# Expert results added into the output in place by the scatter, instead of scattered apart, fetched back and summed

## The edit

The expert rows are scattered straight into the output, with an add done by the DMA. For this, `h2` is stored to the output before the first scatter, and GpSimd waits for that store before its first round. Consecutive experts now come from the four groups in turn, so the two experts of a token are at least four places apart. `y_rows`, its zero fill, its fetch, the one-hot placement of the last two experts, and the final adds and stores are gone; the last two experts are scattered as the others. The index table has one column set instead of two.

```diff
-    y_rows = nc.dram_tensor("y_rows", [4 * SEQ, D // 2], F32).ap()
+    sum_rows = out[0].rearrange("t (h d) -> (t h) d", h=2)
...
-            for a in range(2 * SEQ // P):
-                sp.dma_start(y_rows[2 * P * a:2 * P * (a + 1), :].rearrange("(p h) d -> p (h d)", h=2),
-                             zero_rows[:, :]).then_inc(st_zero, 16)
...
+            def at_place(n):
+                return n % NG, n // NG
...
+            load_down(at_place(4), 4)
+            for i in range(NT):
+                sp.dma_start(out_rows[i], h2[:, i, :]).then_inc(st_out, 16)
...
             for b in range(ROWS):
-                sp.wait_ge(sca[b], 16 * MOVED)
-            for i in range(NT):
-                for k in range(2):
-                    r0 = 2 * (SEQ * k + P * i)
-                    sp.dma_start(yfin[:, i, k, :],
-                                 y_rows[r0:r0 + 2 * P, :].rearrange("(p h) d -> p (h d)", h=2)).then_inc(ld_y[i][k], 16)
-            for i in range(NT - 1):
-                sp.wait_ge(yf_ok, 2 * i + 2)
-                sp.dma_start(out_rows[i], h2[:, i, :]).then_inc(st_out, 16)
...
+                sp.wait_ge(sca[b], 16 * MOVES[b])
...
                 pool.indirect_dma_start(
-                    out=y_rows, out_offset=bass.IndirectOffsetOnAxis(ap=ixs[b][:, 0:1], axis=0),
-                    in_=ye[b][:, :], in_offset=None,
-                    bounds_check=last_result, oob_is_err=False).then_inc(sca[b], 16)
+                    out=sum_rows, out_offset=bass.IndirectOffsetOnAxis(ap=ixs[b][:, 0:1], axis=0),
+                    in_=ye[b][:, :], in_offset=None, compute_op=ALU.add,
+                    bounds_check=last_row, oob_is_err=False).then_inc(sca[b], 16)
...
             pool.sem_inc(chain_g, ROWS)
+            pool.wait_ge(st_out, 16 * NT)
             round_(0, 0, first=True)
             with pool.Fori(1, ROUNDS - 1) as r:
                 round_(r, r * RING)
             last_round(0, 0)
+            left_rows(0, 0)
...
-                pk = pick[:, 2 * i0:2 * i1, :].rearrange("p (i k) (g e) -> p i k g e", k=2, g=NG)
+                pk = pick[:, 2 * i0:2 * i1, :].rearrange("p (i k) (e g) -> p i k g e", k=2, g=NG)
...
-            for s in range(LEFT):
-                for i in range(NT):
-                    ins = ts(put[s][:, P * i:P * (i + 1)], cst[:, C_TOK:C_END], float(2 * P * i), left_row[:, s:s + 1],
-                             ALU.add, ALU.is_equal)
...
+            round_(ROUNDS, ROUNDS * RING, n=LEFT)
             pe.wait_ge(cnt_ok, 1)
...
-            down_left(0)
-            up_products(1, 1, EXPERTS - 1, 16 * LOADS[1])
-            with pe.If(fullest < CAP + 1):
...
-                        add_left(0, n, i, dh, first=n == 0)
-                down_left(1)
...
```

More of the change, by code:

```diff
@@ L60 @@
 MOVES = [len(range(b, EXPERTS, ROWS)) for b in range(ROWS)]
-MOVED = ROUNDS * RING // ROWS
-SUM_BANKS = ((0, 1), (2, 4), (6, 3), (5, 7))
 BRANCH_K = (4, 5, 6, 7, 0, 1, 2, 3)
@@ L68 @@
 C_VA = C_I8 + NE
[L69 to L73, removed]
+C_HALF = C_VA + 2 * NT
+C_END = C_HALF + 1
 NB = len(WINDOWS)
@@ L92, in constants @@
             c[:, C_VA + 2 * t + k] = 2 * (P * t + i) + 1
-            c[:, C_VB + 2 * t + k] = 2 * (P * t + i + SEQ * k) + 1
     c[:, C_HALF] = np.where(i < CAP, -1, 0)
-    c[:, C_FOLD:C_TOK] = i[:, None] % (P // 2) == np.arange(NG + EXPERTS)[None, :]
-    c[:, C_TOK:C_END] = 2 * i[None, :] + (i[:, None] >= CAP)
     b = np.zeros((P, 3, NB, P), np.float32)
@@ L131, in program @@
     wout = w_out[0].rearrange("(k p) n -> p k n", p=P)
-    w1e = w1[0].rearrange("g e (h p c) f -> (g e) p h (c f)", h=2, c=4)
-    w3e = w3[0].rearrange("g e (h p c) f -> (g e) p h (c f)", h=2, c=4)
-    w2e = w2[0].rearrange("g e (j p) d -> (g e) p j d", p=P)
+    w1e = w1[0].rearrange("g e (h p c) f -> g e p h (c f)", h=2, c=4)
+    w3e = w3[0].rearrange("g e (h p c) f -> g e p h (c f)", h=2, c=4)
+    w2e = w2[0].rearrange("g e (j p) d -> g e p j d", p=P)
     hn2_rows = nc.dram_tensor("hn2_rows", [2 * SEQ, D // 2], F32).ap()
-    y_rows = nc.dram_tensor("y_rows", [4 * SEQ, D // 2], F32).ap()
+    sum_rows = out[0].rearrange("t (h d) -> (t h) d", h=2)
     nf_rows = nc.dram_tensor("nf_rows", [HEADS, L], F32).ap()
@@ L152, in program @@
     ones = cst[:, C_ONE:C_ONE + P]
-    fold = cst[:, C_FOLD:C_TOK]
     small = [3.4375]
@@ L254, in program @@
     rank1 = sb("rank1", [P, 2 * NT, P], 43, F32R)
-    row_vals = sb("row_vals", [P, 2 * NT, 2, EXPERTS], 85.5, F32R)
-    rows_kept = sb("rows_kept", [P, 2 * NT, 2, EXPERTS], 60, F32R)
+    row_vals = sb("row_vals", [P, 2 * NT, EXPERTS], 85.5, F32R)
+    rows_kept = sb("rows_kept", [P, 2 * NT, EXPERTS], 60, F32R)
     vals = sb("vals", [P, 2 * NT, 4, EXPERTS], 56, F32R)
@@ L297, in program @@
     cmaxi = held("cmaxi", [P, 1], I32)
-    skip = held("skip", [P, 2, EXPERTS])
-    idx = held("idx", [P, 2, EXPERTS], U32)
+    skip = held("skip", [P, EXPERTS])
+    idx = held("idx", [P, EXPERTS], U32)
     gslot = held("gslot", [P, EXPERTS, 2])
@@ L318, in program @@
     w2s = [sb(f"w2s_{s}", [P, 2, D], at) for s, at in enumerate(w2s_at)]
[L320 to L326, removed]
     ps = [nc.alloc_psum_tensor(f"ps{b}", [P, 512], F32) for b in range(8)]
@@ L345, in program @@
     ld_dn = [sem(f"ld_dn{s}") for s in range(RING)]
-    ld_y = [[sem(f"ld_y{i}_{k}") for k in range(2)] for i in range(NT)]
     ld_half = sem("ld_half")
@@ L395, in program @@
     dn_done, y_ev = sem("dn_done"), sem("y_ev")
[L396 to L399, removed]
     passed = sem("passed")
@@ L469, in _ @@
             sp.dma_start(nfb_flat, nf_pairs[0:1, :].to_broadcast([P, 2 * L])).then_inc(ld_nfb, 16)
-            sp.wait_ge(zeroed, 2)
-            for a in range(2 * SEQ // P):
-                sp.dma_start(y_rows[2 * P * a:2 * P * (a + 1), :].rearrange("(p h) d -> p (h d)", h=2),
-                             zero_rows[:, :]).then_inc(st_zero, 16)
             with sp.Fori(1, PAIRS) as p:
@@ L490, in _ @@
                 if q == 0:
-                    sp.wait_ge(st_zero, 16 * (2 * SEQ // P))
                     sp.dma_start(land_e[0][:, :, :], wout[:, :, 0:512]).then_inc(ld_e[0], 16)
@@ L498, in _, with expert @@
                 sp.dma_start(h2[:, i, :], frames[i]).then_inc(ld_h2, 16)
+            def expert(weights, e):
+                return weights[e[0], bass.ds(e[1], 1)]
+            def at_place(n):
+                return n % NG, n // NG
             def load_up(e, s):
@@ L502, in load_up @@
                     for w, we in enumerate((w1e, w3e)):
-                        sp.dma_start(w13[s][:, w, h:h + 1, :], we[bass.ds(e, 1), :, h, :].rearrange("o p f -> p o f")).then_inc(ld_up[s][h], 16)
+                        sp.dma_start(w13[s][:, w, h:h + 1, :], expert(we, e)[:, :, h, :].rearrange("o p f -> p o f")).then_inc(ld_up[s][h], 16)
             def load_down(e, s):
-                sp.dma_start(w2s[s][:, :, :], w2e[bass.ds(e, 1)].rearrange("o p j d -> p (o j) d")).then_inc(ld_dn[s], 16)
+                sp.dma_start(w2s[s][:, :, :], expert(w2e, e).rearrange("o p j d -> p (o j) d")).then_inc(ld_dn[s], 16)
             def load_expert(e, s, used=None):
@@ L520, in _, with load_later @@
             for s in range(3):
-                load_expert(s, s)
-            load_up(3, 3)
+                load_expert(at_place(s), s)
+            load_up(at_place(3), 3)
             sp.wait_ge(h2_ok, NT + 2)
-            load_up(5, 5)
+            load_up(at_place(5), 5)
             sp.wait_ge(h2_ok, NT + 3)
-            load_down(5, 5)
+            load_down(at_place(5), 5)
             sp.wait_ge(acc_done, OUT0 + 2 * NT)
-            load_down(3, 3)
-            load_up(4, 4)
+            load_down(at_place(3), 3)
+            load_up(at_place(4), 4)
             sp.wait_ge(kept_ok, 1)
             sp.wait_ge(weights_in, 1)
[L534 to L540, removed]
+            load_down(at_place(4), 4)
+            for i in range(NT):
+                sp.dma_start(out_rows[i], h2[:, i, :]).then_inc(st_out, 16)
+            def load_later(e0):
+                with sp.Fori(0, (ROUNDS - 1) // 2) as q:
+                    for n in range(2 * RING):
+                        place = n + RING
+                        e = sp.snap(q * (2 * RING // NG) + place // NG, min_val=0, max_val=NE - 1)
+                        load_expert((place % NG, e), n % RING, e0 + q * (2 * RING) + (n + 1))
                 for s in range(LEFT):
[L542 to L546, removed]
+                    place = ROUNDS * RING + s
+                    load_expert(at_place(place), s, e0 + (place - RING + 1))
+            load_later(0)
             sp.wait_ge(cnt_ok, 1)
@@ L553, in _ @@
                         for s in range(RING):
[L554 to L557, removed]
+                            load_expert(at_place(s), s, blk * EXPERTS)
+                        load_later(blk * EXPERTS)
                 sp.wait_ge(all_landed, 1)
             for b in range(ROWS):
-                sp.wait_ge(sca[b], 16 * MOVED)
```

(123 more changed lines are left out.)

## The computation

```python
# h: (512, 1024) after the mixer block; hn = rmsnorm(h)
def hierarchical_moe(x2, w_group, b_group, w_router, b_router, w1, w3, w2):
    g_prob = softmax(x2 @ w_group + b_group)                # 4 groups, top-1
    g_top, g_idx = lax.top_k(g_prob, 1)
    e_logits = (x2 @ w_router + b_router).reshape(T, 4, 8)  # 8 experts a group
    e_sel = take_along_axis(e_logits, g_idx[:, :, None], axis=1)[:, 0]
    e_top, e_idx = lax.top_k(softmax(e_sel), 2)             # top-2 inside the group
    e_w = e_top / sum(e_top) * g_top
    ...
    for g in range(4):                                      # hidden width 256
        h1 = einsum('td,edf->tef', x2, w1[g]); h3 = einsum('td,edf->tef', x2, w3[g])
        y += einsum('tef,efd->td', silu(h1) * h3 * combine[:, g, :, None], w2[g])
    return y
# output: h + hierarchical_moe(hn)      (512 x 1024, float32)
```

## Where the time went without the edit

| what | value |
|---|---|
| profiled execution | 664.73 us, its span 662.9 us |
| TensorE busy / VectorE / ScalarE / GpSimd | 92% / 43% / 29% / 13% of the span |
| weights `w<-in_w` | 128 DMAs of 512 KB, median 15.5 us from issue to landing |
| weights `w2s<-in_w` | 32 DMAs of 1024 KB, 18.0 us |
| fetch `yfin<-y_rows` | 8 DMAs of 512 KB, 7.3 us |
| zero fill `y_rows<-zero_rows` | 8 DMAs of 512 KB, 6.7 us, issued from 78.1 to 85.6 us |
| eviction to `ye` on ScalarE (L952) | 30, mean 0.60 us |
| scatter `y_rows<-ye` on GpSimd (L633) | 30, mean 1.03 us, issued from 418.4 to 632.9 us |

### Its profile

The page is one execution under the profiler, slowest core; times in us unless marked ns, Lnnn a source line. Parts: engine busy times, 40 slices in busy tenths (PEclk is TensorE's granted clock), DMA queues, the critical chain, the costliest instruction groups (busy, mean ns, idle before and its releaser), DMA issues.

```text
span 662.9 us, 9516 instructions
## 1 busy us (share of the span) xinstructions
PE 607.7 (92%) x3442; PEld 415.0 (63%) x3442; DVE 283.1 (43%) x626; ACT 193.9 (29%) x351; POOL 89.1 (13%) x138
## 2 busy tenths in 40 slices
PE   2799999999999999989999978999999988878886
PEld 1785888876767677668888865554555544444442
DVE  3523334267665666667744265232222222222116
ACT  4532432314444434454445231111111101101110
POOL 3100000000000000000000002342334322222200
PEclk9599999999999999989999998998999988888888
DMA  6794550001523254302089985999999999999966
GB/s 237 156 247 145 193 209 0 1 14 52 95 63 96 63 96 145 108 32 95 20 295 412 408 288 185 368 405 406 406 407 407 408 408 407 407 409 406 402 245 247
DMA packets 63598, 155.68 MB, mean 235 GB/s; under 512 B 12868, under 2 KB 25668, under 8 KB 63568
## 3 DMA queue, kind: packets, MB, share of 16 engines
q1 hardware_dynamic: 58032, 144.98, 60.4%
q0 software_dynamic: 4960, 8.23, 3.4%
q10 hardware_dynamic: 576, 2.10, 0.8%
HBM read 147.04 MB, written 16.27 MB: 246 GB/s over the span
## 4 chain that ended last, share of the span: by engine, by line
PE 66%; DMA 17%; SPq 5%; DVE 4%; issue 4%; ACT 3%; POOL 1%; POOLq 0%; DVEq 0%; ACTq 0%
PE ps L1413 40%; DMA w<-in_w 8%; DMA xg<-hn_rows,ixg 7%; PE ps L1751 5%; PE ps L1781 4%; SPq L503 4%; PE ps L1589 3%; PE ps L1517 2%; DMA wf<-in_w_in 2%; PE ps L1533 2%; PE ps L1734 2%; PE ps L1472 1%; SPq L506 1%; PE ps L1644 1%; ACT probs L799 1%
## 5 line engine op out<-in xcount | busy, mean ns | idle before, releaser
L1751 PE MATMUL ps<-w,xT 128*64 128x256 f32 x1024 | 127.0, 399 | 19.6 <-DMA w<-in_w 18.0
L1751 PEld LDWEIGHTS ps<-w,xT 128*64 128x64 f32 x1024 | 77.6, 142 | 75.7 <-issue 36.4
L952 ACT ACTIVATE ye<-ps 128x512 f32<-128x512 f32 x30 | 17.9, 597 | 156.4 <-PE ps L1781 156.4
L1781 PE MATMUL ps<-w2s,hhT 128*64 128x512 f32 x240 | 59.6, 619 | 0.0
L1327 DVE SCALAR_TENSOR_TENSOR hh<-ps,gcol,ex 128x128 f32<-128x128 f32 x32 | 11.2, 351 | 105.7 <-ACT ex L943 105.7
L633 POOL DMA_INDIRECT y_rows<-ye,ixs x30 | 30.8, 1026 | 24.7 <-POOL ixs L630 24.7
L620 POOL DMA_INDIRECT xg<-hn_rows,ixg x29 | 30.3, 1046 | 22.9 <-POOL ixg L617 22.9
L1330 DVE COPY hhT<-ps 128x128 f32<-128x128 f32 x32 | 9.3, 292 | 53.9 <-PE ps L1771 52.8
L1312 DVE TENSOR_TENSOR xT<-ps,gain_x 128x512 f32<-128x512 f32 x32 | 22.1, 692 | 16.4 <-PE ps L1734 16.2
L799 ACT ACTIVATE probs<-sc,nmx 128x144 f32<-128x144 f32 (+3 forms) x32 | 18.1, 568 | 36.0 <-DVE nmx L1104 36.0
L1781 PEld LDWEIGHTS ps<-w2s,hhT 128*64 128x64 f32 x240 | 14.8, 137 | 21.9 <-issue 18.8
(11 more groups left out here) (300 smaller groups left out, 1186.0 us busy)
## 6 DMA issues: line engine op xcount, KB each, us to landing
w<-in_w SPq DMA_DIRECT2D x128, 512.0 KB, 15.5
w2s<-in_w SPq DMA_DIRECT2D x32, 1024.0 KB, 18.0
land_b<-in_w_in SPq DMA_DIRECT2D x4, 2048.0 KB, 19.7
land_s<-in_w_in SPq DMA_DIRECT2D x8, 1024.0 KB, 10.3
y_rows<-zero_rows SPq DMA_DIRECT2D x8, 512.0 KB, 6.7
land_e<-in_w_out SPq DMA_DIRECT2D x2, 2048.0 KB, 8.9
yfin<-y_rows SPq DMA_DIRECT2D x8, 512.0 KB, 7.3
nfb<-nf_rows SPq DMA_DIRECT2D x4, 528.0 KB, 4.2
```

The costliest lines, as they stand in the source:

```text
L952: act.activation(ye[s % ROWS][:, :], ps[6 + b][:, :], ACT.Copy).then_inc(y_ev, 1)
L1751: last = mm(ps[2 + b][CAP * fh:CAP * (fh + 1), 0:2 * P].rearrange("p (w f) -> p w f", w=2), held, w13[s][:, :, h, k:k + P], start=c == 0 a ...
L1781: last = mm(ps[6 + b][CAP * dh:CAP * (dh + 1), :], hhT[b][:, CAP * j:CAP * (j + 1)], w2s[s][:, j, 512 * dh:512 * (dh + 1)], start=j == 0, ...
```

## A guess before measuring

The prediction took the expert stage, 420 to about 630 us, as bound by the DMA engines, then a serial tail. Terms: 665.65 - 12.5 (tail) + 5 (add) + 1.5 (early store) = about 659.5 us, range 650 to 672.

## Measured

Run time stayed within half a per cent, up by 0.29%.

The changed kernel takes 667.41 us (median of 20 runs, 664.3 to 670.37) against 665.57 us for the kernel before (20 runs, 663.52 to 667.4). The ratio is 1.0029, with a 95% interval of 1.0016 to 1.0042: slower by 0.3%, where 0.9% faster was forecast. The profiled execution has a span of 664.8 us, against 662.9.

The account below looks back on a forecast made before the run.

Parts of the forecast that it names:

- The stream: Expert stage, DMA engines full: the adding scatter's destination read costs 0 us if hidden, 10 if added in full; 5 taken.
- The tail: After the last weights: last w2 product near 642.5 us, end near 650, a gain of 12 to 13 us.
- The early store: Storing h2 first adds 2 MB, 5 us, mostly in slack ahead of 420 us; 1 to 2 us counted with later gather.
- The rival that was named: Expert stage: adding scatter lands in 10 us or more, holds gathers on GpSimd's queue; about 680 us; slower overall given 0.24.

## Review

### Why the prediction was wrong

**Main cause.** The adding scatter takes about twice the DMA engines' time of a plain one, in a stage in which these engines are full. With the add taken out of the changed kernel alone, the time falls from 667.41 to 656.26 us, 11.1 us (1.7% by the ratios to the kernel before, 1.0029 and 0.9862); with the add put alone into the kernel before, it rises by 1.39% (interval 1.07 to 1.72), about 9 us. This loss swallows a gain of about the same size from the dropped fetch, sums and stores at the end. The engine time is read from the share of the software queue: 36.6 us with the add against 22.9 us without, for 8.42 and 8.41 MB. Plain scatters are about half of those 22.9 us, so 13.7 us more is somewhat over a doubling. The single packet records in the traces say the same: 2048 packets of 2 KB with the add took 184 ns each on average, 23.6 us of the 16 engines, where without the add the same rows went in about half as many packets of 4 KB at 167 ns, 10.5 us. The Trainium skill, "DMA: Bandwidth & Descriptors", section "SDMA does more than copy", describes the add as an elementwise reduction of two streams inside the engine; these numbers agree with it.

**The stream.** The prediction saw that the stage is bound by the DMA engines and that a destination must be read, bounded the cost at 10 us if it added in full and 0 if it hid, and took 5. This is the step that failed, and it is a term that was mis-sized: measured 11.1 us. The 5 was the middle of the two bounds, and nothing in the trace spoke for hiding. The 16 engines were at a full share (1.03), so they had no idle time to hide a second read in, and the upper bound was the likely value. The bound itself was also a little low: it priced 4.1 MB more at 407 GB/s, and the engines took 13.7 us for it, of which 11.1 us reached the end.

**The tail.** The prediction put the last w2 product at 642.5 us if the stream didn't change, the end 7.5 us after it, and the gain at 12 to 13 us. Without the add and without the early store the last w2 product ended at 644.6 us and the span at 653.2; against 662.9 before, a gain of 9.7 us in the profiled runs (11.0 by the ratio of the times, 0.9834). The mechanism was right and the size about 2 us too large, in two places. The last expert's up products, 3.8 us in the kernel before, were to run under the activation of the expert before. Only their first half ran ahead of that expert's w2 products, and it waited until 634.5 us for its weights; the second half came behind them, at 639.0 us, and then TensorE stood idle for 1.2 us during the activation, where the kernel before had its one-hot products. And after the last product come the eviction, index copy, issue and landing, 8.6 us, not 7.5.

**The early store.** Of the 2 MB, 5 us of engine time, 1 to 2 us were forecast to show, since the engines had slack ahead of 420 us. With the add already left out, leaving out the store and GpSimd's wait for it as well took the time from 656.26 to 654.66 us, 1.6 us. This step was right.

**The sum.** By the runs the terms are -11.0 us for the dropped ending, +1.6 for the store and +11.1 for the add, from 665.57 us to 667.3. That this meets the measured 667.41 proves nothing, since each term is the difference of two neighbours in one chain of kernels. What counts is the size of each: the forecast had -12.5, +1.5 and +5 (from 665.65 that is 659.65, given as about 659.5). The first term was 1.5 us too hopeful and the last 6.1 us too low.

**The rival that was named.** The prediction's way to a slower time was an adding scatter that lands late and holds up the gathers. Landing did grow, from a median of 6.0 to 7.5 us, issue on GpSimd from 1.03 to 1.60 us, and TensorE's waits for gathered rows from 3.9 to 13.1 us. So the effect exists, but landing stayed under the 10 us of that rival, and the engines were not idle for it. With the add left out and 5.1 MB of plain copies put into the same stage the kernel took 669.22 us, with scatters that issue in 1.03 us and land in 5.9. Engine time alone is enough.

**The order of the experts.** Taking the experts from the four groups in turn costs nothing that shows. The kernel with that order but neither add nor early store issued its last weight load at 622.7 us, the kernel before at 622.6, and from 420 to 610 us both moved 405 to 407 GB/s. The order is needed for another reason: both experts of a token add to the same rows. The Trainium skill, "DMA: Bandwidth & Descriptors", section "Rules for kernel authors", says that an accumulating DMA reads its destination and writes it later, so that another write in between is lost; no run here shows that loss.

**What stays open.** In the changed kernel 13.7 us of engine time moved the last weight load by 10 us and the time by 11.1; in the kernel before, 12.6 us moved the time by about 9. The scatters issued after the last weight load may be a part of the difference; how the rest was absorbed was not measured.

### What to carry to other kernels

Price an adding scatter like this one by engine time, at about twice the plain scatter, and not by the bytes that the profile counts. Where it fell into a stage with its DMA engines at a full share, most of it showed: 11.1 of 13.7 us in one kernel, about 9 of 12.6 in the other. An ending that costs 17 us once can be as cheap as 32 small costs inside a full stream. Where a term is bounded by "hides" and "adds in full", look at the share of the resource it needs: at a full share, take the upper bound.

### What the runs showed of the hardware

- An adding scatter of 2048 rows of 2 KB made 2048 packets more than the plain one (7168 against 5120), about half of them under 512 B (13753 such packets against 12712), and took 13.7 us more of the 16 engines for 4.2 MB scattered. With the add each row was a packet of 2 KB of its own, 184 ns on average; without it, two rows mostly shared a packet of 4 KB, 167 ns. The read of the destination isn't in the counted traffic: HBM read is 142.76 MB with the add and without it.
- GpSimd needs 1.60 us to issue it, against 1.03 us for the plain one; in the busy stage it lands in a median of 7.5 us, against 6.0.
- 2 MB stored just ahead of a full stream cost only 1.6 us of the 5 us that they take by an estimate at 407 GB/s, since without the store the engines had been at a share of 0.58 from 404 to 411 us and 0.80 from 411 to 420.
